# Twelve slots for landed weights in a two-layer decoder step on eight cores

## The chip, the cores and the metric

The kernel runs on the eight cores of one Trainium2 chip, each with its own program copy and its own share of the tokens. A run's time is that of its slowest core, in microseconds (us). A core has TensorE (PE) for matrix products, VectorE (DVE), ScalarE (ACT) and GpSimd (POOL) for elementwise work, and SyncE (SP), which here only issues transfers. Sixteen DMA engines per core bring data from memory.

## What is computed

One inference step of two layers of width 1024, in float32, for a prompt of 512 tokens and for 8 sampled sequences of 4 tokens. Layer 0 mixes tokens with attention in a window of 128 (12 query heads, 4 key heads, query and key norm, rotary, a learned sink per head); layer 1 with a gated convolution of three taps. Beside either stands a cross attention of 4 heads into 256 memory tokens, whose keys and values are projected from the memory (prompt) or cached (samples). Each layer ends with a squared-ReLU feed-forward of 4096. In short, for layer i:

```
h  = rms_norm(x, norm_mix[i])
z  = h @ w_in[i]                     # queries, keys, values or gates, and the cross queries
o  = concat(mixer(z), softmax(qx @ mk[i].T * scale) @ mv[i])
x  = x + o @ w_out[i]
x  = x + square(relu(rms_norm(x, norm_mlp[i]) @ w_up[i])) @ w_down[i]
```

where `mk, mv = rms_norm(mem, norm_mem[i]) @ w_mem_kv[i]`, keys normed per head. Besides `x` the step returns the new keys, values, convolution state and memory keys and values; `o_kc` is the part of the sampled sequences' self key cache that is kept.

## The kernel before

Each core has 70 rows of its own (64 prompt tokens, 4 sampled, 2 of halo) and recomputes the 128 tokens before them for keys and values. All weights pass every core: they are cut into 92 units of 128 x 2048 float32 (1 MiB), in the order in which TensorE uses them. Units 0 to 5 make keys, values and queries of layer 0, 6 to 9 the memory's keys and values of both layers, 10 to 13 the output projection, then come the feed-forward of layer 0, the convolution layer from 46 on, its output projection at 56, and the last feed-forward, 60 to 91.

A product in float32 is made of three faster ones. ScalarE copies a landed unit from its slot in `w_stage` to a rounded high part in one of 4 buffers of `w_hi` (`split_hi`, `copy` at L743); VectorE subtracts it from the landed one and writes the low part over it, in the same slot (`w_lo`, `split_lo`, L1074, and for halves L1089 and L1152). TensorE multiplies high by high, low by high and high by low (L353 to L355). Its last product of a unit raises `w_used`. SP issues all loads from one list, in order; the load of unit n waits there for `w_used` of unit n - `NSTG`, with `NSTG` = 10 slots. Where SP waits, everything behind it in the list waits.

Each engine's instructions are in a fixed order written by hand, and an engine that waits holds what is behind it. The order around the change, in time:

- SP issues tokens, halo, units, constants and the memory `memx`; behind unit 7 the cached self keys (`kT`, L306), the cached values and the masks; then unit 8, the cached cross keys of both layers (`mkT`), the cached cross values (`xvs`), and all other units.
- GpSimd clears the unused parts of `qT` and `qxT` at the start (`q_zero`).
- ScalarE squares the queries (L795), sums the squares of the memory tokens (L773), and takes the roots (L777, and L782 for heads). VectorE inverts the roots of the memory (`invert`, L1111), then sums the query heads' squares (L1193, L1195), inverts, and normalises and turns the queries (L1202 to L1208). TensorE transposes them (L585).
- GpSimd squares the memory keys (`square_memory`, L1468) into `s`, and VectorE sums them.
- TensorE makes the self scores (L554), the cross scores (L502), turns the probabilities, and ScalarE copies them to `pT` (`probs_out`, L743).
- Near 103 us GpSimd issues four outputs: `o_kv`, `o_kc`, `o_vc` and `o_m`.

In a feed-forward layer ScalarE converts units ahead and applies the squared ReLU in between (L961, L963); TensorE turns the result (L654) for the down projection, which gathers in `dn`.

Of the kernel before, what the change touches and what calls it, by code (L numbers as in the profile page):

```python
# [19 lines left out]
D = 1024  # L20
# [36 lines left out]
NSTG, NHI = 10, 4  # L57
# [29 lines left out]
def build_kernel(nc, xm, xh, mem, wst, ca, cb, kcT, vc, xkT, xv, o_y, o_kv, o_kc, o_vc, o_m, o_cv):  # L87
# [60 lines left out]
    s, _ = place("s", [128, 768], at=at)  # L148
    oT_lo, _ = place("oT_lo", [128, KC, T], f32r)
# [30 lines left out]
    with ExitStack() as ctx:  # L180
# [26 lines left out]
        out_a, out_kv, out_y = sem("out_a"), sem("out_kv"), sem("out_y")  # L207
# [75 lines left out]
        @block.sync  # L283
        def _(sp):
            def weights(n):

                if n >= NSTG:
                    sp.wait_ge(w_used, n - NSTG + 1)
                sp.dma_start(w_stage[:, n % NSTG, :], wst[n]).then_inc(w_in[n % NSTG], 16)  # L289

            sp.dma_start(x[0:T, :], xm).then_inc(ld["x"], 16)
            for j in range(2):
                w = slice(j * 2 * NW, (j + 1) * 2 * NW)
                sp.dma_start(w_stage[:, 0, w], wst[0, :, w]).then_inc(w_in[0] if j else w_first, 16)
# [24 lines left out]
            sp.wait_ge(out_y, 16 * len(Y_PARTS))  # L319
            sp.wait_ge(out_a, 16 * 5)  # L320

        @block.tensor
        def _(pe):
# [23 lines left out]
            def half_unit(out, n, hi, lo, ks, first, last, j0, j1):  # L347

                sh, sl = n % NHI, n % NSTG
                for j in range(j0, j1):  # L350
                    w = slice(j * NW, (j + 1) * NW)
                    a_hi, a_lo = hi(ks[j]), lo(ks[j])
                    pe.matmul(out, a_hi, w_hi[:, sh, w], start=(first and j == 0), stop=False)  # L353
                    pe.matmul(out, a_lo, w_hi[:, sh, w], start=False, stop=False)  # L354
                    mm = pe.matmul(out, a_hi, w_lo[:, sl, w], start=False, stop=(last and j == KU - 1))  # L355
                return mm
# [132 lines left out]
            def cross_scores(l):  # L489

                pe.wait_ge(qxT_out, l + 1)
                pe.wait_ge(mkT_out, l + 1)
                pe.wait_ge(ld["xk"], 32)
                pe.wait_ge(q_zero, 1)
                banks = [tp_take((f"sx{l}", p), (s_exp, E_X[l] + p + 1)) for p in range(2)]
                for k in range(2):
                    for part in range(2):
                        for p in range(2):  # L500
                            r = slice(64 * p, 64 * p + 64)
                            mm = pe.matmul(banks[p][0:T, k * NMEM:(k + 1) * NMEM], qxT[r, part, k, :], mkT[r, l, k, part * NMEM:(part + 1) * NMEM],  # L502
                                           start=(part == 0), stop=(part == 1))
                            if k and part:
                                mm.then_inc(tp_full, 1)
# [235 lines left out]
        def _(act):  # L741
# [3 lines left out]
            def split_hi(*units):  # L745
                for n in units:

                    act.wait_ge(w_in[n % NSTG], 16 * (n // NSTG + 1))
                    if n >= NHI:
                        act.wait_ge(w_used, n - NHI + 1)  # L750
                    gains = mem_unit(n)
                    if gains is None:
                        ins = copy(w_hi[:, n % NHI, :], w_stage[:, n % NSTG, :])
                    else:
                        for j in range(KU):
                            w = slice(j * NW, (j + 1) * NW)
                            ins = copy(w_hi[:, n % NHI, w], w_stage[:, n % NSTG, w], scale=gains[j])
# [68 lines left out]
            def mk_out(l):  # L826
                tp_wait(act, f"mkT{l}")
                copy(mkT[:, l, :, 0:NMEM], tp_bank(f"mkT{l}")[:, :].rearrange("p (c t) -> p c t", c=2)).then_inc(mkT_out, 1)
# [14 lines left out]
            for j in range(KU):  # L843
                w = slice(j * NW, (j + 1) * NW)
                act.wait_ge(w_in[0] if j >= 2 else w_first, 16)
                copy(w_hi[:, 0, w], w_stage[:, 0, w]).then_inc(w_first_hi if j + 1 < KU else w_his, 1)
# [6 lines left out]
            def halves_hi(n):  # L853
# [3 lines left out]
                for j in range(2):  # L857
                    w = slice(j * 2 * NW, (j + 1) * 2 * NW)
                    copy(w_hi[:, n % NHI, w], w_stage[:, n, w]).then_inc(w_his if j else w_half_hi, 1)
# [57 lines left out]
            cross_exps(0, 0)  # L917
            probs_out(0)
# [140 lines left out]
        def _(dve):  # L1059
# [8 lines left out]
            def split_lo(*units):  # L1068
                for n in units:

                    gains = mem_unit(n)
                    if gains is None:
                        dve.wait_ge(w_his, n + 1)
                        ins = dve.tensor_tensor(w_lo[:, n % NSTG, :], w_stage[:, n % NSTG, :], w_hi[:, n % NHI, :].bitcast(f32), ALU.subtract)  # L1074
                    else:
                        for j in range(KU):
                            w = slice(j * NW, (j + 1) * NW)
                            dve.wait_ge(*((w_mem_hi, mem_part(n, j)) if j + 1 < KU else (w_his, n + 1)))
                            ins = dve.scalar_tensor_tensor(w_lo[:, n % NSTG, w], w_stage[:, n % NSTG, w], gains[j],
                                                           w_hi[:, n % NHI, w].bitcast(f32), ALU.mult, ALU.subtract)  # L1080
# [4 lines left out]
            def half_lo(n, j):  # L1085
# [3 lines left out]
                ins = dve.tensor_tensor(w_lo[:, n % NSTG, w], w_stage[:, n % NSTG, w], w_hi[:, n % NHI, w].bitcast(f32), ALU.subtract)  # L1089
# [47 lines left out]
            for j in range(KU):  # L1137
# [3 lines left out]
                dve.tensor_tensor(w_lo[:, 0, w], w_stage[:, 0, w], w_hi[:, 0, w].bitcast(f32), ALU.subtract).then_inc(w_los if last else w_first_lo, 1)  # L1141
# [6 lines left out]
            def halves_lo(n):  # L1148
                for j in range(2):
                    w = slice(j * 2 * NW, (j + 1) * 2 * NW)  # L1150
                    dve.wait_ge(*((w_his, n + 1) if j else (w_half_hi, HALVED.index(n) + 1)))
                    dve.tensor_tensor(w_lo[:, n, w], w_stage[:, n, w], w_hi[:, n % NHI, w].bitcast(f32), ALU.subtract).then_inc(w_los if j else w_half_lo, 1)  # L1152
# [36 lines left out]
            for b in range(2):  # L1189
                invert(128, R_MEM + b)  # L1190
# [4 lines left out]
            dve.tensor_reduce(hst[0:T, 0, HC["q"] + 8:HC["q"] + 16], qsq[:, 8:16, :], AX.X, ALU.add).then_inc(h_sum, 1)  # L1195
            invert_heads("q", T, 16)
# [13 lines left out]
            def memory_lo(n, *parts):  # L1210

                for j in parts:
                    w = slice(j * NW, (j + 1) * NW)
                    dve.wait_ge(*((w_mem_hi, mem_part(n, j)) if j + 1 < KU else (w_his, n + 1)))
                    dve.scalar_tensor_tensor(w_lo[:, n % NSTG, w], w_stage[:, n % NSTG, w], mem_unit(n)[j], w_hi[:, n % NHI, w].bitcast(f32),  # L1215
# [7 lines left out]
            sum_heads("mk0", s[:, 0:512], 128, 8)  # L1223
# [213 lines left out]
        def _(pool):  # L1437
# [20 lines left out]

            def memory_parts(l):
                return zm[:, l, :, 0:256].rearrange("p b (h d) -> p b h d", d=HD), (s_late if l else s)[:, 0:512].rearrange("p (b h d) -> p b h d", b=2, d=HD)  # L1460

            def square_memory(l):
                k, sq = memory_parts(l)
                pool.wait_ge(acc_free, acc_read((f"m{l}", 1)))
                if l == 0:

                    pool.wait_ge(k_done, 2)
# [19 lines left out]

            square_memory(0)
# [15 lines left out]
            pool.dma_start(o_kc, kT[:, :, H + T + ST:KEYS]).then_inc(out_a, 16)  # L1504
# [8 lines left out]
            pool.wait_ge(out_a, 16 * 5)  # L1513
# [120 lines left out]
```

## Time and profile before

| what | value |
|---|---|
| median of 3 timed runs | 330.5 us (330.49 to 330.69) |
| the profiled execution's own time | 332.98 us |
| its span, first to last instruction, on the slowest core (core 7) | 331.2 us |
| spans of the eight cores | 327.7 to 331.2 us |
| busy: PE, DVE, ACT, POOL | 95%, 80%, 76%, 8% of the span |
| moved by DMA | 101.22 MB, mean 306 GB/s |

The profile is of one execution. Its rows give start and length in us of an instruction, the engine, the line of the kernel, what is written and read, and in brackets how long the engine was idle before it and what ended that; where no core is named it is core 7, the slowest. A line can be that of a helper that many places call; the buffers tell them apart. The execution's own time is longer than its span by 1.8 us.

### The profile page before, as it was taken

Reading aid. Unit: us, or ns where it says so; the run is one execution under the profiler, and the core shown is the slowest. Engines: PE = TensorE matmul, PEld = TensorE weight load, DVE = VectorE, ACT = ScalarE, POOL = GpSimd, SP = SyncE. Lnnn points to the kernel's source line nnn. Section 1 sums busy time; section 2 is a strip of 40 time slices with the busy share of each in tenths; the row PEclk is TensorE's granted clock in tenths of the full one; section 3 lists DMA queues with packets and bytes.
Section 4 is the critical chain, followed back from the end, with each engine's and each line's share of the span. In section 5 each row is a group of like instructions: output and inputs, shape, how many; then the busy total and the mean of one; then the engine's idle time right before and its main releaser. Section 6 shows DMA issues by size and latency. Waiting matters only on the chain.

```text
span 331.2 us, 4188 instructions; the slowest of 8 cores (327.7 to 331.2 us)
## 1 busy us (share of the span) xinstructions
PE 315.6 (95%) x1590; PEld 197.6 (60%) x1590; DVE 264.8 (80%) x271; ACT 252.4 (76%) x306; POOL 25.2 (8%) x39
## 2 busy tenths in 40 slices
PE   8799997999999999999999999899999999999975
PEld 3466685777656666666666555565566656665642
DVE  3479879886797879777978887899988797797672
ACT  3696987896787866976887798988778688677660
POOL 1020004521037000000000000100000000000000
PEclk9999999999999999999999999999999999999999
DMA  7999999993799999999999999999999999999801
GB/s 205 310 340 328 321 355 330 337 299 116 253 301 333 291 335 314 338 348 318 342 348 340 339 338 344 340 331 328 339 332 340 345 339 336 349 332 343 290 17 34
DMA packets 15891, 101.22 MB, mean 306 GB/s; under 512 B 1820, under 2 KB 3306, under 8 KB 4096
## 3 DMA queue, kind: packets, MB, share of 16 engines
q1 hardware_dynamic: 15456, 100.33, 90.6%
q0 software_dynamic: 272, 0.54, 0.4%
q8 instruction: 13, 0.21, 0.3%
q10 hardware_dynamic: 144, 0.09, 0.1%
q14 instruction: 6, 0.05, 0.0%
HBM read 100.14 MB, written 0.82 MB: 305 GB/s over the span
## 4 chain that ended last, share of the span: by engine, by line
PE 58%; DMA 15%; DVE 13%; ACT 8%; issue 3%; SPq 2%; DVEq 0%; ACTq 0%
DMA w_stage<-wst 15%; PE acc L353 10%; PE acc L355 9%; PE acc L354 9%; PE dn L353 8%; PE dn L354 8%; PE dn L355 8%; ACT w_hi L743 4%; DVE w_lo L1074 4%; DVE w_lo L1089 3%; PE tp L554 1%; PE tp L654 1%; SPq L289 1%; ACT z L743 1%; ACT p_x L810 1%
## 5 line engine op out<-in xcount | busy, mean ns | idle before, releaser
L1074 DVE TENSOR_TENSOR w_lo<-w_stage,w_hi 128x2048 fp32r<-128x2048 f32 x77 | 173.9, 2293 | 28.0 <-ACT w_hi L743 27.9
L743 ACT ACTIVATE w_hi<-w_stage 128x2048 fp32r<-128x2048 f32 (+2 forms) x94 | 166.4, 1799 | 15.3 <-DMA w_stage<-wst 10.5
L353 PE MATMUL acc<-w_hi,xT_hi 128*70 128x512 f32 (+1 forms) x192 | 77.3, 403 | 4.0 <-DVE w_lo L1074 1.1
L355 PE MATMUL acc<-w_lo,xT_hi 128*70 128x512 f32 (+1 forms) x192 | 75.6, 394 | 0.0
L354 PE MATMUL acc<-w_hi,xT_lo 128*70 128x512 f32 (+1 forms) x192 | 75.5, 393 | 0.0
L353 PE MATMUL dn<-w_hi,uT_hi 128*70 128x512 f32 (+1 forms) x128 | 50.6, 395 | 0.0
L354 PE MATMUL dn<-w_hi,uT_lo 128*70 128x512 f32 (+1 forms) x128 | 50.3, 393 | 0.0
L355 PE MATMUL dn<-w_lo,uT_hi 128*70 128x512 f32 (+1 forms) x128 | 50.3, 393 | 0.0
L353 PEld LDWEIGHTS acc<-w_hi,xT_hi 128*70 128x70 f32 (+1 forms) x192 | 26.7, 139 | 23.6 <-issue 4.2
L355 PEld LDWEIGHTS acc<-w_lo,xT_hi 128*70 128x70 f32 (+1 forms) x192 | 26.7, 139 | 17.9
L354 PEld LDWEIGHTS acc<-w_hi,xT_lo 128*70 128x70 f32 (+1 forms) x192 | 26.8, 139 | 14.6
L743 ACT ACTIVATE uT_hi<-tp 128x280 fp32r<-128x280 f32 (+1 forms) x16 | 6.4, 403 | 30.5 <-PE tp L654 30.5
L355 PEld LDWEIGHTS dn<-w_lo,uT_hi 128*70 128x70 f32 (+1 forms) x128 | 17.8, 139 | 12.0
L354 PEld LDWEIGHTS dn<-w_hi,uT_lo 128*70 128x70 f32 (+1 forms) x128 | 17.7, 139 | 11.5
L353 PEld LDWEIGHTS dn<-w_hi,uT_hi 128*70 128x70 f32 (+1 forms) x128 | 17.7, 139 | 11.5
L1089 DVE TENSOR_TENSOR w_lo<-w_stage,w_hi 128x1024 fp32r<-128x1024 f32 x14 | 16.9, 1214 | 1.1 <-ACT w_hi L743 1.1
L353 PE MATMUL acc<-w_hi,mT_hi 128*128 128x512 f32 x32 | 13.7, 428 | 0.2 <-DVE w_lo L1215 0.2
L353 PE MATMUL acc<-w_hi,oT_hi 128*70 128x512 f32 (+1 forms) x32 | 12.8, 400 | 0.3 <-DVE oT_lo L1272 0.3
L355 PE MATMUL acc<-w_lo,oT_hi 128*70 128x512 f32 (+1 forms) x32 | 12.6, 395 | 0.0
L354 PE MATMUL acc<-w_hi,oT_lo 128*70 128x512 f32 (+1 forms) x32 | 12.6, 393 | 0.0
L355 PE MATMUL acc<-w_lo,mT_hi 128*128 128x512 f32 x32 | 12.6, 393 | 0.0
L354 PE MATMUL acc<-w_hi,mT_lo 128*128 128x512 f32 x32 | 12.5, 391 | 0.0
(162 smaller groups left out, 335.3 us busy)
## 6 DMA issues: line engine op xcount, KB each, us to landing
w_stage<-wst SPq DMA_DIRECT2D x91, 1024.0 KB, 18.0
w_stage<-wst SPq DMA_DIRECT2D x2, 512.0 KB, 6.8
memx<-mem SPq DMA_DIRECT2D x1, 1024.0 KB, 20.0
xhalo<-xh SPq DMA_DIRECT2D x1, 512.0 KB, 9.8
mkT<-xkT SPq DMA_DIRECT2D x2, 256.0 KB, 17.2
xvs<-xv SPq DMA_DIRECT2D x1, 512.0 KB, 14.0
x<-xm SPq DMA_DIRECT2D x1, 280.0 KB
con_b<-cb SPq DMA_DIRECT2D x1, 192.0 KB, 15.2
```

Of the source, the lines that this page charges most:

```text
L289: sp.dma_start(w_stage[:, n % NSTG, :], wst[n]).then_inc(w_in[n % NSTG], 16)
L353: pe.matmul(out, a_hi, w_hi[:, sh, w], start=(first and j == 0), stop=False)
L354: pe.matmul(out, a_lo, w_hi[:, sh, w], start=False, stop=False)
L355: mm = pe.matmul(out, a_hi, w_lo[:, sl, w], start=False, stop=(last and j == KU - 1))
L554: mm = pe.matmul(banks[p][0:T, a:b], qT[r, int(part > 0), c, :], kT[r, kv // 2, k:k + b - a], start=(part == 0), stop=(part == 2))
L654: mm = pe.transpose(bank[:, c * rows:(c + 1) * rows], u_act[0:rows, g % 2, c * 128:(c + 1) * 128], ident[0:rows, 0:rows])
L743: return act.activation(out, in_, ACT.Copy, **kw)
L810: return act.activation(dst, src, ACT.Exp, bias=smx[0:T, 0, stat:stat + 1], scale=-1.0, accum_out=smx[0:T, 1, stat:stat + 1])
L1074: ins = dve.tensor_tensor(w_lo[:, n % NSTG, :], w_stage[:, n % NSTG, :], w_hi[:, n % NHI, :].bitcast(f32), ALU.subtract)
L1089: ins = dve.tensor_tensor(w_lo[:, n % NSTG, w], w_stage[:, n % NSTG, w], w_hi[:, n % NHI, w].bitcast(f32), ALU.subtract)
```

## The change

The number of slots, `NSTG`, goes from 10 to 12. The room (16 KB in each partition) comes from buffers that now share an address:

- `mkT`, the turned memory keys with the cached ones, is kept once for both layers. The cached keys of layer 1 are loaded after the cross scores of layer 0.
- `kT` (self keys) and `pxT` (cross probabilities) lie where `pT` (self probabilities) lies. So `o_kc`, which is read from `kT`, is issued by GpSimd as soon as the cached keys have landed, and ScalarE waits for `out_kc` ahead of the first copy to `pT`. The load of the cached keys waits for the halo's transposes.
- `xvs`, the cached cross values, lies in the second half of `memx`. Its load waits until the memory tokens have been transposed and squared, with units 12 and on behind it.
- `qT` lies where the halo's tokens and `s` lay. GpSimd clears it after the self keys are done.
- The squares of the memory keys go to `s_late` in both layers.

On VectorE the inversion of the memory's roots goes behind the two sums of the query heads' squares. The slots become one tensor each, with the same instructions on them.

```diff
-NSTG, NHI = 10, 4
+NSTG, NHI = 12, 4
...
-    w_stage, at = place("w_stage", [128, NSTG, UNIT])
-    w_lo, _ = place("w_lo", [128, NSTG, UNIT], f32r, at)
-    w_hi, _ = place("w_hi", [128, NHI, UNIT], f32r)
+    w_stage, w_lo = [], []
+    for i in range(NSTG):
+        tile, at = place(f"w_stage{i}", [128, UNIT])
+        w_stage.append(tile)
+        w_lo.append(place(f"w_lo{i}", [128, UNIT], f32r, at)[0])
+    w_hi = [place(f"w_hi{i}", [128, UNIT], f32r)[0] for i in range(NHI)]
...
+    xvs, _ = place("xvs", [128, 2, 2, NXH * HD], at=at_mem + D * 4)
...
-    qT, _ = place("qT", [128, 2, CC, T])
-    kT, _ = place("kT", [128, 2, KEYS])
...
-    mkT, _ = place("mkT", [128, 2, 2, XKEYS])
-    xvs, _ = place("xvs", [128, 2, 2, NXH * HD])
+    mkT, _ = place("mkT", [128, 2, XKEYS])
...
-    pT, _ = place("pT", [128, 2, 2, GRP * T])
-    pxT, at = place("pxT", [128, 2, 4, T])
+    pT, at = place("pT", [128, 2, 2, GRP * T])
+    pxT, _ = place("pxT", [128, 2, 4, T], at=at)
+    kT, _ = place("kT", [128, 2, KEYS], at=at)
...
+    qT, _ = place("qT", [128, 2, CC, T], at=at)
...
+            sp.wait_ge(tp_full, TP.index(("xh", 1)) + 1)
             sp.dma_start(kT[:, :, H + T:KEYS], kcT).then_inc(ld["kc"], 16)
...
             weights(8)
-            for l in range(2):
-                sp.dma_start(mkT[:, l, :, NMEM:XKEYS], xkT[:, l]).then_inc(ld["xk"], 16)
+            def cached_keys(l):
+                sp.dma_start(mkT[:, :, NMEM:XKEYS], xkT[:, l]).then_inc(ld["xk"], 16)
+
+            cached_keys(0)
+            for n in range(9, NSTG):
+                weights(n)
+
+            sp.wait_ge(n_ssq, R_MEM + 2)
+            sp.wait_ge(tp_full, TP.index(("mem", 3)) + 1)
             sp.dma_start(xvs[:, :, :, :], xv).then_inc(ld["xv"], 16)
-            for n in range(9, NU):
+            for n in range(NSTG, U_MEM[1] + 1 + NSTG):
+                weights(n)
+
+            sp.wait_ge(tp_full, TP.index(("sx0", 1)) + 1)
+            cached_keys(1)
+            for n in range(U_MEM[1] + 1 + NSTG, NU):
                 weights(n)
...
             cross_exps(0, 0)
+            act.wait_ge(out_kc, 16)
             probs_out(0)
...
             split_lo(7)
-            for b in range(2):
-                invert(128, R_MEM + b)
             qsq = q_sq[0:T, :].rearrange("p (h d) -> p h d", d=HD)
...
             dve.tensor_reduce(hst[0:T, 0, HC["q"] + 8:HC["q"] + 16], qsq[:, 8:16, :], AX.X, ALU.add).then_inc(h_sum, 1)
+            for b in range(2):
+                invert(128, R_MEM + b)
             invert_heads("q", T, 16)
...
-            pool.memset(qT[:, 0, :, 0:ST], 0.0)
-            pool.memset(qT[:, 1, :, ST:T], 0.0)
             pool.memset(qxT[:, 0, :, 0:ST], 0.0)
-            pool.memset(qxT[:, 1, :, ST:T], 0.0).then_inc(q_zero, 1)
+            pool.memset(qxT[:, 1, :, ST:T], 0.0)
...
+            pool.wait_ge(k_done, 2)
+            pool.memset(qT[:, 0, :, 0:ST], 0.0)
+            pool.memset(qT[:, 1, :, ST:T], 0.0).then_inc(q_zero, 1)
...
+            pool.wait_ge(ld["kc"], 16)
+            pool.dma_start(o_kc, kT[:, :, H + T + ST:KEYS]).then_inc(out_kc, 16)
             square_memory(0)
...
-            pool.dma_start(o_kc, kT[:, :, H + T + ST:KEYS]).then_inc(out_a, 16)
```

## Rows read from the trace of the kernel before

**Rows 1.** The page: TensorE's busy time, and DMA in 40 slices.

```profile
PE 315.6 (95%) x1590; PEld 197.6 (60%) x1590; DVE 264.8 (80%) x271; ACT 252.4 (76%) x306; POOL 25.2 (8%) x39
...
DMA  7999999993799999999999999999999999999801
```

**Rows 2.** Stages: us, busy PE, PEld, DVE, ACT, POOL, clock, DMA share, GB/s.

```profile
64.00:76.00 12.00, 11.78 (x85) 8.72 (x81) 10.67 (x16) 10.62 (x26) 3.66 (x3) 1.00 0.84 280
76.00:84.00 8.00, 8.00 (x69) 5.98 (x68) 5.22 (x8) 5.60 (x8) 1.04 (x1) 1.00 0.38 140
84.00:92.00 8.00, 8.00 (x39) 4.90 (x38) 6.22 (x7) 5.67 (x4) 0.00 (x0) 1.00 0.81 253
...
120.00:184.00 64.00, 64.00 (x299) 39.29 (x298) 52.66 (x32) 49.20 (x40) 0.00 (x0) 1.00 0.99 335
```

**Rows 3.** SP's issues of units 18 and 19: start, length, line.

```profile
62.09 0.33 SPq L289 DMA_DIRECT2D w_stage<-wst  x1
...
78.48 0.33 SPq L289 DMA_DIRECT2D w_stage<-wst  x1
```

**Rows 4.** The chain of waits, 280 to 331 us: start, length, what.

```profile
294.03 21.35 DMA w_stage<-wst
...
317.22 0.68 ACT u_act L961
```

**Rows 5.** Waits of 290 to 331 us, core 7 then core 2: total, times, longest.

```profile
PE tp L654 <- ACT u_act L963: 2.0, 1, 2.0
...
PE tp L654 <- ACT u_act L963: 1.1, 1, 1.1
```

**Rows 6.** Spans of three cores.

```profile
core 0: 328.5 us, clock 1.000
...
core 2: 330.0 us, clock 1.000
...
core 7: 331.2 us, clock 0.999
```

**Rows 7.** VectorE, then ScalarE, on core 7 around the sums of the queries.

```profile
41.27 2.73 DVE L1079 SCALAR_TENSOR_TENSOR w_lo<-w_stage,con_a,w_hi 128x512 fp32r<-128x512 f32 x4
45.27 0.35 DVE L1111 RECIPROCAL rstd<-rms 128x1 f32<-128x1 f32 x2 [1.26 <-ACT rms L777]
45.53 0.66 DVE L1193 TENSOR_REDUCE head_stats<-q_sq 70x8 f32<-70x512 f32 x1
46.12 0.67 DVE L1195 TENSOR_REDUCE head_stats<-q_sq 70x8 f32<-70x512 f32 x1
...
44.96 0.46 ACT L777 ACTIVATE rms<-ssq,con_a 128x1 f32<-128x1 f32 x2
46.82 0.31 ACT L782 ACTIVATE head_stats<-head_stats,con_a 70x16 f32<-70x16 f32 x1 [1.40 <-DVE head_stats L1195]
```

**Rows 8.** TensorE's transposes of the queries, core 7 then core 2.

```profile
51.49 0.59 PE L585 MATMUL tp<-con_a,z 70*128 70x70 f32 x6 [1.54 <-DVE z L1208]
...
50.80 0.59 PE L585 MATMUL tp<-con_a,z 70*128 70x70 f32 x6 [1.09 <-DVE z L1208]
```

**Rows 9.** GpSimd's squares of the memory keys, and VectorE beside them.

```profile
51.19 2.47 POOL L1468 TENSOR_TENSOR s<-zm 128x512 f32<-128x512 f32 x1 [29.56 <-ACT zm L743]
...
52.68 1.26 DVE L1220 TENSOR_TENSOR z<-z,head_stats 70x256 f32<-70x256 f32 x1
53.97 0.42 DVE L1221 TENSOR_TENSOR z<-z,con_b 70x256 f32<-70x256 f32 x1
```

**Rows 10.** Cached keys: issue, landing, output's landing, and the copy to `pT`.

```profile
13.38 1.96 SPq L306 DMA_DIRECT2D kT<-kcT  x1
...
kT<-kcT SPq DMA_DIRECT2D x1, 128.0 KB, 26.7
...
o_kc<-kT POOLq DMA_DIRECT2D x1, 124.0 KB, 9.0
...
68.28 0.56 ACT L743 ACTIVATE pT<-tp 128x210 f32<-128x210 f32 x2
```

More of the change, by code:

```diff
@@ L206, in build_kernel @@
         dve_ch, pool_ch = sem("dve_chain"), sem("pool_chain")
-        out_a, out_kv, out_y = sem("out_a"), sem("out_kv"), sem("out_y")
+        out_a, out_kv, out_kc, out_y = sem("out_a"), sem("out_kv"), sem("out_kc"), sem("out_y")
         EV = [(key, h) for key in ("x", "xh", "mlp0", "mix1", "mlp1") for h in range(2)]
@@ L288, in weights @@
                     sp.wait_ge(w_used, n - NSTG + 1)
-                sp.dma_start(w_stage[:, n % NSTG, :], wst[n]).then_inc(w_in[n % NSTG], 16)
+                sp.dma_start(w_stage[n % NSTG][:, :], wst[n]).then_inc(w_in[n % NSTG], 16)
             sp.dma_start(x[0:T, :], xm).then_inc(ld["x"], 16)
@@ L293, in _ @@
                 w = slice(j * 2 * NW, (j + 1) * 2 * NW)
-                sp.dma_start(w_stage[:, 0, w], wst[0, :, w]).then_inc(w_in[0] if j else w_first, 16)
+                sp.dma_start(w_stage[0][:, w], wst[0, :, w]).then_inc(w_in[0] if j else w_first, 16)
             sp.dma_start(xhalo[:, :], xh).then_inc(ld["xh"], 16)
@@ L319, in _ @@
             sp.wait_ge(out_y, 16 * len(Y_PARTS))
-            sp.wait_ge(out_a, 16 * 5)
+            sp.wait_ge(out_a, 16 * 4)
         @block.tensor
@@ L352, in half_unit @@
                     a_hi, a_lo = hi(ks[j]), lo(ks[j])
-                    pe.matmul(out, a_hi, w_hi[:, sh, w], start=(first and j == 0), stop=False)
-                    pe.matmul(out, a_lo, w_hi[:, sh, w], start=False, stop=False)
-                    mm = pe.matmul(out, a_hi, w_lo[:, sl, w], start=False, stop=(last and j == KU - 1))
+                    pe.matmul(out, a_hi, w_hi[sh][:, w], start=(first and j == 0), stop=False)
+                    pe.matmul(out, a_lo, w_hi[sh][:, w], start=False, stop=False)
+                    mm = pe.matmul(out, a_hi, w_lo[sl][:, w], start=False, stop=(last and j == KU - 1))
                 return mm
@@ L494, in cross_scores @@
                 pe.wait_ge(mkT_out, l + 1)
-                pe.wait_ge(ld["xk"], 32)
+                pe.wait_ge(ld["xk"], 16 * (l + 1))
                 pe.wait_ge(q_zero, 1)
@@ L501, in cross_scores @@
                             r = slice(64 * p, 64 * p + 64)
-                            mm = pe.matmul(banks[p][0:T, k * NMEM:(k + 1) * NMEM], qxT[r, part, k, :], mkT[r, l, k, part * NMEM:(part + 1) * NMEM],
+                            mm = pe.matmul(banks[p][0:T, k * NMEM:(k + 1) * NMEM], qxT[r, part, k, :], mkT[r, k, part * NMEM:(part + 1) * NMEM],
                                            start=(part == 0), stop=(part == 1))
@@ L752, in split_hi @@
                     if gains is None:
-                        ins = copy(w_hi[:, n % NHI, :], w_stage[:, n % NSTG, :])
+                        ins = copy(w_hi[n % NHI][:, :], w_stage[n % NSTG][:, :])
                     else:
@@ L756, in split_hi @@
                             w = slice(j * NW, (j + 1) * NW)
-                            ins = copy(w_hi[:, n % NHI, w], w_stage[:, n % NSTG, w], scale=gains[j])
+                            ins = copy(w_hi[n % NHI][:, w], w_stage[n % NSTG][:, w], scale=gains[j])
                             if j + 1 < KU:
@@ L827, in mk_out @@
                 tp_wait(act, f"mkT{l}")
-                copy(mkT[:, l, :, 0:NMEM], tp_bank(f"mkT{l}")[:, :].rearrange("p (c t) -> p c t", c=2)).then_inc(mkT_out, 1)
+                copy(mkT[:, :, 0:NMEM], tp_bank(f"mkT{l}")[:, :].rearrange("p (c t) -> p c t", c=2)).then_inc(mkT_out, 1)
             def probs_out(kv):
@@ L845, in _ @@
                 act.wait_ge(w_in[0] if j >= 2 else w_first, 16)
-                copy(w_hi[:, 0, w], w_stage[:, 0, w]).then_inc(w_first_hi if j + 1 < KU else w_his, 1)
+                copy(w_hi[0][:, w], w_stage[0][:, w]).then_inc(w_first_hi if j + 1 < KU else w_his, 1)
             sum_squares(x[0:T, :], T, R_MAIN)
@@ L858, in halves_hi @@
                     w = slice(j * 2 * NW, (j + 1) * 2 * NW)
-                    copy(w_hi[:, n % NHI, w], w_stage[:, n, w]).then_inc(w_his if j else w_half_hi, 1)
+                    copy(w_hi[n % NHI][:, w], w_stage[n][:, w]).then_inc(w_his if j else w_half_hi, 1)
             halo_hi(0)
@@ L1078, in split_lo @@
                             dve.wait_ge(*((w_mem_hi, mem_part(n, j)) if j + 1 < KU else (w_his, n + 1)))
-                            ins = dve.scalar_tensor_tensor(w_lo[:, n % NSTG, w], w_stage[:, n % NSTG, w], gains[j],
-                                                           w_hi[:, n % NHI, w].bitcast(f32), ALU.mult, ALU.subtract)
+                            ins = dve.scalar_tensor_tensor(w_lo[n % NSTG][:, w], w_stage[n % NSTG][:, w], gains[j],
+                                                           w_hi[n % NHI][:, w].bitcast(f32), ALU.mult, ALU.subtract)
                             if j + 1 < KU:
@@ L1088, in half_lo @@
                 dve.wait_ge(w_his, n + 1)
-                ins = dve.tensor_tensor(w_lo[:, n % NSTG, w], w_stage[:, n % NSTG, w], w_hi[:, n % NHI, w].bitcast(f32), ALU.subtract)
+                ins = dve.tensor_tensor(w_lo[n % NSTG][:, w], w_stage[n % NSTG][:, w], w_hi[n % NHI][:, w].bitcast(f32), ALU.subtract)
                 if j:
@@ L1140, in _ @@
                 dve.wait_ge(*((w_his, 1) if last else (w_first_hi, j + 1)))
-                dve.tensor_tensor(w_lo[:, 0, w], w_stage[:, 0, w], w_hi[:, 0, w].bitcast(f32), ALU.subtract).then_inc(w_los if last else w_first_lo, 1)
+                dve.tensor_tensor(w_lo[0][:, w], w_stage[0][:, w], w_hi[0][:, w].bitcast(f32), ALU.subtract).then_inc(w_los if last else w_first_lo, 1)
             for h in range(2):
@@ L1222, in _ @@
             memory_lo(8, 2, 3)
-            sum_heads("mk0", s[:, 0:512], 128, 8)
+            sum_heads("mk0", s_late[:, :], 128, 8)
             invert_heads("mk0", 128, 8)
@@ L1465, in square_memory @@
                 if l == 0:
-                    pool.wait_ge(k_done, 2)
+                    pool.wait_ge(n_ssq, R_MEM + 2)
                 pool.tensor_tensor(sq, k, k, ALU.mult).then_inc(h_sq, 1)
@@ L1512, in _ @@
                 pool.dma_start(o_cv[2 * i:2 * i + 2], z[r:r + 2, 0:1536].rearrange("p (i two c) -> p i two c", two=2, c=256)[:, :, 1, :]).then_inc(out_a, 16)
-            pool.wait_ge(out_a, 16 * 5)
+            pool.wait_ge(out_a, 16 * 4)
 def kernel(**inputs):
```

8 lines of the change are left out of this document (4 added, 4 removed).

## The prediction, made before the changed kernel was run

> **What bounds the kernel now.** I read the page first, for what is full over time. TensorE's row says 95% busy, and the DMA row of the 40 slices stands at 9 nearly throughout, with one hole about a quarter of the way in and a fall at the end [rows 1]. So two things are nearly full, and the question is which ends last in which stage. The table by stages answers it [rows 2]. In the first feed-forward layer (120 to 184 us) TensorE has 64.00 of 64 us: it sets the pace there, although DMA is at 0.99. In 64 to 76, 76 to 84 and 84 to 92 us DMA has 0.84, 0.38 and 0.81: the stream starves in the attention stage for 12 x 0.16 + 8 x 0.62 + 8 x 0.19 = 8.4 us. Why it starves stands in the issue rows of SP [rows 3]: one unit goes out at 62.09 us, the next only at 78.48. Issue n waits for the use of unit n - 10, so ten slots were full and TensorE, busy with attention, freed none.
>
> What that starving costs later is at the end. The chain of waits enters a transfer at 294.03 us that lasts 21.35 us, then ScalarE's squared ReLU at 317.22 [rows 4]. ScalarE converts units in order, so a unit that lands late holds the ReLU queued behind it, and TensorE waits: 2.0 us on core 7 and 1.1 us on core 2 [rows 5]. Core 0, which has no such wait, ends at 328.5 against 330.0 and 331.2 us [rows 6]. So the stream is the bound only in the last 25 us and only on some cores; for the rest it is spare.
>
> The third place is the start of attention. VectorE idles 1.26 us at 45.27 us waiting for the square root of the memory sums, although the two reductions of the queries behind it need only squares made before; ScalarE then idles 1.40 us for those reductions [rows 7], and TensorE 1.54 us for the queries they lead to, on core 2 1.09 [rows 8].
>
> **The change, part by part.** *Twelve slots.* Units 20 and 21 now go where 18 and 19 go today, at 62.09 and 78.48 us. Two units more are two units of stream: at 335 GB/s [rows 2] one unit of 1.049 MB takes 3.13 us, so the stream is 6.3 us ahead from there on, less than the 8.4 us of starving, so the slots pay in full. After 92 us it is fed as now. That lead removes the end stall if it exceeds the stall plus whatever TensorE itself gets ahead: 2.0 + 1.4 = 3.4 us at most. It does, with 2.9 us to spare. The gain is therefore not 6.3 but the stall: 2.0 us on core 7, 1.1 on core 2, 0 on core 0.
>
> The bound above would be the whole 6.3 us, if the stream set the end. The full TensorE of [rows 2] excludes it: a unit that lands earlier waits longer in its slot.
>
> *The moved reciprocals.* The two `invert(128, R_MEM + b)` go behind the reductions. ScalarE's square roots of the memory sums end at 44.96 + 0.46 = 45.42 us. VectorE is free at 41.27 + 2.73 = 44.00; two reductions take 1.25 us (from 45.53 to 46.12 + 0.67), so they end at 45.25, inside the time ScalarE is still busy. The query root starts at 45.45 in place of 46.82 us [rows 7]: 1.37 us less. The reciprocals (0.35 us for both) fit beside the root (0.31). TensorE can take up only its idle time: 1.54 us on core 7, so 1.37 there; 1.09 on core 2, and I take 1.0 there [rows 8]. From below the gain is 0, if another engine is late just behind. I take 1.2.
>
> The nearest candidate for that is GpSimd. Its squares of the memory keys run 2.47 us at 51.19, and in them a VectorE multiply of 70x256 takes 1.26 us where the next one, of the same shape, takes 0.42 [rows 9]. The squares still wait for ScalarE's read of the memory panel, so they move less than VectorE does and may meet another instruction. Bounds: 0.84 us lost again, or 0.84 us gained; I take 0, since one such meeting is in the row already. The Trainium skill (SBUF — State Buffer, Who interferes with whom) says that a VectorE instruction with two SBUF inputs contends with a GpSimd instruction that reads SBUF; the row agrees, 1.26 against 0.42 us.
>
> *The moves at no cost, with their cover.* The self keys' load now waits for the halo's turn. Cover: fourteen transfers are issued ahead of it. Gone, it would delay only cached keys, needed at the first score. The cross values' load waits for the memory sums (45 us), and units 12 to 20 stand behind it on SP. Cover: units 9 to 11 ahead of them, 9.4 us of stream, and the full ring: the starving shows that all ten slots held landed units, so 8.4 us of lateness in this stage costs nothing. The second layer's cached keys wait on SP for the first cross scores, behind unit 20, and unit 21 waits behind them; it could not go before 78 us anyway. GpSimd clears `qT` after the self keys are done, and issues `o_kc` before the squares: it idles 29.56 us ahead of them [rows 9]. ScalarE's copies and VectorE's subtractions are the same instructions on separately named slots: 0. One output fewer at 104 us, one more at 41.
>
> *The one new wait on the path.* The self keys share room with the turned probabilities, so ScalarE waits for `o_kc` to have landed ahead of the copy at 68.28 us. `o_kc` reads the cached keys, which land 26.7 us after their issue at 13.4, so at 40; it took 9.0 us [rows 10], giving 50. The cover is 18 us, 17 after the shift. Gone, each us of lateness is a us of attention, because the exponentials, the probabilities and the values are queued behind that wait.
>
> **Sum.** On the profiled execution: core 7, 331.2 - 1.4 - 2.0 = 327.8; core 2, 330.0 - 1.0 - 1.1 = 327.9; core 0, 328.5 - 1.4 = 327.1 us. The slowest comes to 327.9, so 3.3 less, and the execution's own time from 332.98 to 329.7 (1.8 us lie outside the span).
>
> The timed runs are 330.5, 2.48 below that execution. How much of the end stall they hold is unknown. If all of it: 330.5 - 3.3 = 327.2. If the same 1.8 us lie outside their span, it is 328.7, below even the slowest core without its stall (331.2 - 2.0 = 329.2), so none: 330.5 - 1.2 = 329.3. The second lies nearer to the rows of core 0 [rows 6]; I take 0.7 of the 2.0 us. **330.5 - 1.2 - 0.7 = 328.6 us.**
>
> **Rivals.**
> 1. *Both terms whole* (0.17): timed runs have the stall of core 7. For it: both of the slowest cores wait at the end [rows 5]. Against: the 2.48 us. 327.2 us.
> 2. *The slots do nothing that is timed and the early queries are absorbed* (0.20): the queries arrive earlier, but TensorE's memory panels, ScalarE's reads or GpSimd's squares are late next. For it: TensorE is busy up to 49.95 us (51.49 - 1.54), and the 1.09 us of idle on core 2 are all it can give [rows 8]. Against: VectorE's own line from the queries to the first scores has no other wait. 329.8 to 330.5 us.
> 3. *Slower* (0.07): the wait for `o_kc`. For it: the cached keys took 26.7 us behind the full stream. Against: GpSimd's own queue took 9.0 beside the same stream [rows 10]. It decides once the landing takes over 27 us; over 29 us the gain is gone, and 31 us give about 332.6. The Trainium skill (SBUF — State Buffer, SBUF: two separate sides) speaks for it: GpSimd writes the descriptors of its own transfers, and can't while VectorE holds the port that they share. By that rule this transfer could be late; the row, beside a working VectorE, has 9.0 us.
> 4. *The stream is the bound throughout* (0.02): 330.5 - 6.3 = 324.2 us. Against: [rows 2], TensorE at 64.00 of 64.
>
> The forecast has 0.50, from 328.0 to 329.6. A last 0.04 is for a collision that I don't see, split between no change and slower.
>
> **Chances and range.** A measurement of this kernel tells about 0.2%, 0.7 us, from no change. Faster: 0.50 + 0.17 + 0.02, and 0.06 of rival 2 (its lower end), 0.75. Same: 0.14 of rival 2 and 0.02, 0.16. Slower: 0.07 + 0.02, 0.09. The range 327.0 to 330.0 takes the forecast, rival 1 and the lower part of rival 2.
>
> **What would show it.** Slots right: SP has issued two units more by 62 us, DMA's share in 76 to 84 us rises from 0.38 to over 0.9, and no core's TensorE waits for the ReLU at the end. If it still does, the lead was lost on the way. Reciprocals right: no idle of VectorE ahead of the reductions, the query root at 45.5 us, TensorE's query turn about 1 to 1.4 us earlier with no idle, and the first feed-forward layer as much earlier. If the turn is earlier and the layer isn't, it was absorbed (rival 2). `o_kc` right: landing before 55 us and no ScalarE idle at 67 us. Wrong altogether: a longer stretch from 50 to 84 us.

## The result, and the profile after

| | before | after |
|---|---|---|
| median of the timed runs | 330.6 us (330.49 to 330.83) | 328.76 us (328.69 to 328.94) |
| ratio, 95% interval | | 0.9931 [0.9905, 0.9957] |
| the profiled execution: own time, span | 332.98, 331.2 us | 328.69, 326.9 us |

The forecast was 328.6 us. Seven executions of the experiments below (347.8 to 365.0 us), in which the cores of one die showed a lower granted clock, are left out of all times. The time outside the span is 1.8 us in both profiled executions, so the timed runs of before had a span of about 328.7: the profiled one, with its wait of 2.0 us at the end, was unusually long. The gain is 1.84 us, and a ratio of 1 lies outside the interval, although the two spans differ by 4.3.

The page of the changed kernel answers [rows 1]: TensorE's busy time, and DMA in 40 slices.

```profile
PE 313.9 (96%) x1590; PEld 197.6 (60%) x1590; DVE 264.3 (81%) x271; ACT 251.4 (77%) x306; POOL 24.3 (7%) x39
...
DMA  7999999999999999999999999999999999999101
```

The hole in DMA's row is gone. By stages, as [rows 2] (length, busy time and count of each engine, granted clock, DMA share, GB/s), on core 1, the slowest:

```profile
64.00:76.00 12.00, 11.75 (x83) 8.94 (x82) 10.12 (x12) 9.63 (x22) 2.32 (x2) 1.00 1.01 347
76.00:84.00 8.00, 8.00 (x62) 5.59 (x62) 4.57 (x7) 6.35 (x7) 1.04 (x1) 1.00 0.99 314
84.00:92.00 8.00, 8.00 (x42) 4.97 (x41) 7.41 (x9) 6.21 (x4) 0.00 (x0) 1.00 1.01 342
```

0.84, 0.38 and 0.81 became 1.01, 0.99 and 1.01; in 76 to 84 us the eight cores had 0.38 to 0.51 before and 0.97 to 1.01 now. SP's issues (start, length) show the two slots: unit 20 goes out where unit 18 did [rows 3], unit 21 where 19 did.

```profile
60.08 0.33 SPq L292 DMA_DIRECT2D w_stage<-wst  x1
...
76.48 0.33 SPq L292 DMA_DIRECT2D w_stage<-wst  x1
```

At the end nothing waits for a transfer. This is ScalarE's only wait from 240 us to the end (total, times, longest), here of core 7 and alike on the other cores: it waits for TensorE. TensorE's wait for the squared ReLU [rows 5], before on five of the eight cores (0.9 to 2.0 us), is on none.

```profile
ACT uT_hi L759 <- PE tp L670: 17.2, 8, 2.5
```

At the start of attention, VectorE and then ScalarE on core 1, which answer to [rows 7] (start, length, instruction, and idle time before it):

```profile
43.26 0.67 DVE L1208 TENSOR_REDUCE head_stats<-q_sq 70x8 f32<-70x512 f32 x1
43.85 0.67 DVE L1210 TENSOR_REDUCE head_stats<-q_sq 70x8 f32<-70x512 f32 x1
44.86 0.35 DVE L1128 RECIPROCAL rstd<-rms 128x1 f32<-128x1 f32 x2 [0.33 <-ACT rms L793]
45.25 0.25 DVE L1146 RECIPROCAL head_stats<-head_stats 70x16 f32<-70x16 f32 x1
...
44.54 0.47 ACT L793 ACTIVATE rms<-ssq,con_a 128x1 f32<-128x1 f32 x2
44.92 0.30 ACT L798 ACTIVATE head_stats<-head_stats,con_a 70x16 f32<-70x16 f32 x1
```

The reductions start without idle, and the query root follows the memory roots at once: it starts 0.38 us behind them, where it was 1.86 (46.82 - 44.96). That is 1.48 us. TensorE comes to the queries out of a running matmul; the idle of [rows 8] is gone:

```profile
49.64 0.39 PE L371 MATMUL acc<-w_lo,mT_hi 128*128 128x512 f32 x1
49.87 0.35 PE L601 MATMUL tp<-con_a,z 70*128 70x70 f32 x3
```

And the early output of the cached keys, GpSimd's squares with the two VectorE multiplies beside them ([rows 9]), and the copy that waits for the output ([rows 10]):

```profile
38.43 0.85 POOL L1508 DMA_DIRECT2D o_kc<-kT  x1 [6.90 <-DMA kT<-kcT]
50.85 1.23 POOL L1487 TENSOR_TENSOR s_late<-zm 128x512 f32<-128x512 f32 x1 [11.57 <-ACT zm L759]
...
50.77 0.42 DVE L1237 TENSOR_TENSOR z<-z,head_stats 70x256 f32<-70x256 f32 x1
51.22 1.15 DVE L1238 TENSOR_TENSOR z<-z,con_b 70x256 f32<-70x256 f32 x1
...
o_kc<-kT POOLq DMA_DIRECT2D x1, 124.0 KB, 7.5
...
66.27 0.56 ACT L759 ACTIVATE pT<-tp 128x210 f32<-128x210 f32 x2
```

The output landed at 38.43 + 7.5 = 45.9 us, 20 us before it is needed. The meeting with GpSimd moved from the first multiply to the second (1.26 and 0.42 before, 0.42 and 1.15 now). The Trainium skill (SBUF — State Buffer, Who interferes with whom) has VectorE contending with GpSimd's reads when both its inputs lie in SBUF. The rows agree: in both traces the slow multiply is the one that starts while the squares run.

### The profile page after: what moved, and what is told of

It is laid out like the page before. It is cut to its first block, busy times and chain, and to the rows that moved or that the text cites. A ratio compares the mean times of both kernels' runs of the same rounds, so it can differ in the third digit from the quotient of the medians.

```text
span 326.9 us, 4190 instructions; the slowest of 8 cores (325.3 to 326.9 us)
## 1 busy us (share of the span) xinstructions
PE 313.9 (96%) x1590; PEld 197.6 (60%) x1590; DVE 264.3 (81%) x271; ACT 251.4 (77%) x306; POOL 24.3 (7%) x39
## 4 chain that ended last, share of the span: by engine, by line
PE 70%; DVE 14%; ACT 6%; DMA 6%; issue 2%; SPq 1%; DVEq 0%; ACTq 0%
PE acc L369 13%; PE acc L370 12%; PE acc L371 12%; PE dn L369 9%; PE dn L370 9%; PE dn L371 9%; DMA w_stage<-wst 6%; DVE w_lo L1091 5%; ACT w_hi L759 4%; DVE w_lo L1106 3%; PE tp L670 1%; PE tp L570 1%; DVE w_lo L1169 1%; ACT p_x L826 1%; DVE xT_lo L1117 1%
## 5 line engine op out<-in xcount | busy, mean ns | idle before, releaser
L369 PEld LDWEIGHTS dn<-w_hi,uT_hi 128*70 128x70 f32 (+1 forms) x128 | 17.7, 139 | 11.6
```

The costliest lines, as they stand in the source:

```text
L369: pe.matmul(out, a_hi, w_hi[sh][:, w], start=(first and j == 0), stop=False)
```

## The experiments

They ran in three sessions, each on a chip of its own: the first four kernels, then eight slots, the late output and the early queries, then the three repeated parts. The kernel before took 331.5 to 331.7 us in them (medians). A step that serves below as a ruler: the time from TensorE's last matmul on unit 7 (the last of the first layer's memory units ahead of the queries) to its last on unit 8. Between them lie the query turn and most of the scores.

**The reciprocals alone.** The kernel before, with this edit only:

```diff
             split_lo(7)
-            for b in range(2):
-                invert(128, R_MEM + b)
             qsq = q_sq[0:T, :].rearrange("p (h d) -> p h d", d=HD)
...
             dve.tensor_reduce(hst[0:T, 0, HC["q"] + 8:HC["q"] + 16], ...)
+            for b in range(2):
+                invert(128, R_MEM + b)
             invert_heads("q", T, 16)
```

> The kernel before with one edit, the two reciprocals of the memory behind the sums of the queries; ten slots, nothing else moved. Theory A (the two traces compared): all of the attention gain is this edit, 1.6 to 1.75 us, and the timed runs of before hold hardly any end stall, so the ratio is 0.9947 to 0.9952, about the whole change. Theory B (the prediction's sizes): 1.2 us, 0.9964. Theory C: the moved loads, not this edit, brought the queries forward; ratio 1.000.

Measured: 329.84 us, ratio 0.9949 [0.9925, 0.9973], the ratio of Theory A. The ruler went from 11.6 us on five cores (11.9 to 12.2 on the others) to 10.0 on most (10.3 and 10.4 on two). On core 2, where the prediction let TensorE take 1.0 us at most, it went from 11.66 to 10.01, so 1.65. TensorE's rows show how 1.09 us of idle can give 1.5. First before, core 2; the query turn of [rows 8] lies between these two:

```profile
49.33 0.39 PE L355 MATMUL acc<-w_lo,mT_hi 128*128 128x512 f32 x1
...
51.55 0.47 PE L353 MATMUL acc<-w_hi,mT_hi 128*128 128x512 f32 x1 [0.16 <-DVE w_lo L1215]
```

and with the reciprocals moved, core 2:

```profile
48.75 0.39 PE L355 MATMUL acc<-w_lo,mT_hi 128*128 128x512 f32 x1
48.98 0.54 PE L585 MATMUL tp<-con_a,z 70*128 70x70 f32 x6
49.46 0.47 PE L353 MATMUL acc<-w_hi,mT_hi 128*128 128x512 f32 x1
```

From the start of the matmul ahead of the turn to the start of the one behind it: 2.22 us before, 0.71 now. The idle column counts from the modelled end of the matmul before (0.39 us), but a matmul that needn't wait starts 0.23 us after the start of its predecessor, inside that time. So 0.16 us of overlap came back as well, and the small wait for the memory units behind the turn (0.16) went too; the rest of the 1.65 is the turn itself, now overlapped, and 0.13 us at the next turn.

**The slots and the moves, without the reciprocals.** The changed kernel with its two `invert` lines back ahead of the reductions.

> The changed kernel with the two reciprocals back ahead of the sums: twelve slots and all moves alone. Theory A: 0 to 0.3 us faster than before, 0.999 to 1.000; DMA no longer starves near 80 us, VectorE idles 1.26 us ahead of the sums again, no ReLU wait at the end. Theory B: 0.7 us, 0.998. Theory C: the whole 1.8 us, 0.9945.

Measured: 331.6 us, ratio 0.9989 [0.9967, 1.001]. The ruler stays at 11.6, and no core waits for the ReLU in the profiled execution. DMA is as full as after (core 4):

```profile
76.00:84.00 8.00, 8.00 (x68) 6.00 (x67) 4.70 (x8) 6.38 (x8) 1.04 (x1) 1.00 1.03 330
```

So the starving is gone, and the interval does not tell a gain from none.

**Ten slots.** The changed kernel with `NSTG = 10`.

> The changed kernel with ten slots: moves and reciprocals without the two slots. Theory A: as the reciprocals alone, 0.995, as the moves cost nothing; DMA starves near 80 us as before, and units land just in time at the end on some cores. Theory B: 0.9964. If the moves cost something that the slots pay back, over 0.996 and slower than the reciprocals alone.

Measured: 328.95 us, ratio 0.9915 [0.9887, 0.9943], faster than either theory has it. DMA's share on core 4 is 0.95 already (0.81 to 0.96 on the eight):

```profile
76.00:84.00 8.00, 8.00 (x54) 5.17 (x51) 4.92 (x5) 6.29 (x6) 0.76 (x1) 1.00 0.95 304
```

That is no earlier stream. The 786 KB of cross keys and values (512 KB and 256 KB in the page's issues) no longer stand ahead of unit 9, but with ten slots unit 10 and all behind it wait on SP for the memory sums (unit 10 goes out at 44.1 us on core 0, in place of 35.6), and a new hole opens there. First the reciprocals alone, then ten slots, both core 0 (last column GB/s):

```profile
44.00:48.00 4.00, 4.00 (x20) 3.28 (x19) 3.81 (x8) 3.08 (x7) 0.00 (x0) 1.00 1.02 335
104.00:120.00 16.00, 16.00 (x76) 9.85 (x75) 13.04 (x8) 12.00 (x10) 0.00 (x0) 1.00 1.01 317
```

```profile
44.00:48.00 4.00, 4.00 (x20) 3.26 (x19) 3.81 (x8) 3.07 (x7) 0.00 (x0) 1.00 0.66 152
104.00:120.00 16.00, 16.00 (x77) 9.85 (x76) 13.04 (x8) 11.93 (x10) 0.00 (x0) 1.00 1.01 334
```

In the mean of the eight cores the ten-slot kernel moves 1.0 MB less in 44 to 64 us and 1.1 MB more in 64 to 92, so that by 92 us it has moved 27.8 MB, no more than the reciprocals alone (27.8 and 27.6 in their two profiles). Twelve slots have moved 29.0 MB. What the moves bring with ten slots comes later: in 104 to 120 us the stream runs at 331 GB/s in place of 308 and 312, and with the loads alone at 329 in place of 312. There GpSimd issues three outputs instead of four, as `o_kc` went out at 38 us. That fits, but no run moves `o_kc` alone.

**The changed kernel beside them.**

> The changed kernel as it is, once more, beside the three others on the same chip. Every theory: 0.9944, and the difference to the reciprocals alone is what the slots and moves are worth: A 0 to 0.3 us, B 0.7 us.

Measured: 328.85 us, ratio 0.9908 [0.9883, 0.9933]; in time twelve slots are not told from ten. Theory A's reason falls with it: it had the reciprocals as about the whole change.

**The parts again.** The lowest times of the reciprocals alone and of the whole change agreed (328.34 and 328.37), their medians did not, so both ran once more, with a third kernel: the later loads and shared rooms alone, with ten slots and the reciprocals where they were.

> The kernel before with only the two reciprocals of the memory behind the reductions, a second time, to tell it from the whole change. Theory (the reciprocals alone gain what TensorE idled between the uses of units 7 and 8, 1.6 us on every core, and what the rest of the change adds is a reserve that only some executions need): the fastest executions agree with the changed kernel's, 328.3 to 328.5 us, but the slowest core waits for the squared ReLU at the end in about half of them, so that the median is 0.7 to 1.2 us above the changed kernel's. Rival (the difference seen the first time, 329.84 against 328.85, was chance): medians within 0.3 us.

> The change without the moved reciprocals and with ten slots: the later loads and shared rooms alone. Theory (the 786 KB of cross keys and values that no longer stand ahead of unit 9 bring the stream forward by 2.3 us at most, so that most cores lose the wait at the end): the use of unit 7 to that of unit 8 takes 11.6 us as before, DMA's share in 76 to 84 us is about 0.9, and the median is 0.2 to 0.8 us under the kernel before. Rival (the reserve comes from the slots, not from the loads): DMA's share in 76 to 84 us stays under 0.6 and the time is that of the kernel before.

> The changed kernel once more, on the chip of the other two. Theory: 328.7 to 328.9 us, no wait for the ReLU at the end on any core, 10.0 us from the use of unit 7 to that of unit 8. Rival: as the reciprocals alone.

Measured: reciprocals alone 330.37 us, 0.996 [0.9939, 0.998]; loads alone 330.72 us, 0.9976 [0.9955, 0.9997]; the whole 328.85 us, 0.9912 [0.9887, 0.9936]. The gap of the first to the whole, 1.0 the first time, is 1.5 now, so it is hardly chance; but the fastest execution of the reciprocals alone took 329.43 us this time, not the 328.3 to 328.5 expected. In the profiled execution of the reciprocals alone TensorE waits for the ReLU on three cores, longest on core 5. DMA's share in 76 to 84 us is this there, and does not order the cores: core 7 has 0.43 and no wait.

```profile
PE tp L654 <- ACT u_act L963: 1.6, 1, 1.6
```

```profile
76.00:84.00 8.00, 8.00 (x60) 5.46 (x58) 4.86 (x6) 6.25 (x7) 1.04 (x1) 1.00 0.65 231
```

With the loads alone no core shows that wait, though the share only rose to 0.72 at most (core 4), less than the 0.9 expected, and by 92 us the stream has moved no more than before (27.2 and 27.1 MB, means):

```profile
76.00:84.00 8.00, 8.00 (x69) 6.04 (x68) 4.97 (x8) 6.10 (x8) 1.04 (x1) 1.00 0.72 259
```

Over all executions compared in the three sessions (the sets of a kernel taken together):

| kernel | executions | mean span of all cores | mean of the slowest core | no core at a clock of 0.995 or less: executions, median time |
|---|---|---|---|---|
| before | 53 | 328.59 us | 329.92 us | 31, 331.3 us |
| loads alone, ten slots | 12 | 328.12 | 328.96 | 10, 330.7 |
| loads and twelve slots | 9 | 328.09 | 329.32 | 4, 330.6 |
| reciprocals alone | 24 | 326.94 | 328.43 | 19, 329.9 |
| reciprocals and loads, ten slots | 6 | 326.28 | 327.08 | 6, 329.0 |
| the whole change | 12 | 326.30 | 326.92 | 10, 328.8 |

On the mean core the parts add up: reciprocals -1.65, loads -0.47 or -0.66, slots eleven and twelve 0. On the slowest core, which is what is timed, the reciprocals give 1.49 alone, and the loads another 1.35 behind them. The stream got ahead with TensorE (with the reciprocals alone the last unit lands 3.6 and 2.2 us earlier in the two profiles), but not enough to end the wait on every core.

The last column was chosen after the result. It leaves out executions in which a core's mean granted clock was 0.995 or less, which is what a drop to 0.50 for some 3.4 us makes. Such drops hit 22 of 53 executions of the kernel before. Some may come of the waits, as on core 5 of the loads alone (below), but in two profiles one came at 10 to 15 us, long before the query wait. Without them the loads, with or without the two slots, are worth 0.6 to 0.7 us alone and 0.9 to 1.1 behind the reciprocals.

**Eight slots.** The changed kernel with `NSTG = 8`; its second loop of loads then begins at unit 9.

> The changed kernel with eight slots in place of twelve; all else of the change stays. Theory (the slots only fill a reserve; TensorE sets the time while the reserve lasts): with ten slots DMA is busy 0.94 or more in 64 to 92 us and the last units are converted 2.0 to 4.2 us after they land, where 1.9 is the least that shows no waiting, so the reserve at the end is 0.1 to 2.3 us. Two slots fewer take two units, 2 x 3.13 = 6.3 us, so the stream must starve by some 6 us more in 76 to 92 us and TensorE wait 4 to 6 us in the last layers: 333 to 335 us, slower than the kernel before. Rival (the number of slots is worth nothing because TensorE sets the pace everywhere, as ten and twelve suggest): within 0.3% of the changed kernel, 328.9 us.

Measured: 337.29 us, ratio 1.0161 [1.0134, 1.0188], so 8.4 us above the changed kernel, beyond the 4 to 6. The cores tell two losses apart. Core 4 spans 331.4 us, 5.1 above the changed kernel's mean core: its ring starves (0.68 in 76 to 84 us), TensorE waits for the ReLU in two places, and behind the second wait the granted clock is 0.66 and 0.50 in 318 to 320 and 320 to 322 us.

```profile
76.00:84.00 8.00, 8.00 (x55) 5.35 (x55) 4.84 (x6) 6.29 (x7) 1.04 (x1) 1.00 0.68 221
```

```profile
PE tp L670 <- ACT u_act L980: 3.1, 2, 2.1
```

Core 1, 335.9 us, lost 4.3 us more in the ruler (14.35). That is the edit's own doing: with eight slots, unit 9 has to be issued behind SP's wait for the memory sums and behind the cross values. SP on core 1, then TensorE's wait of 50 to 64 us there and the granted clock behind it, which makes the rest of the 4.3:

```profile
44.16 0.34 SPq L323 DMA_DIRECT2D xvs<-xv  x1
44.55 5.34 SPq L292 DMA_DIRECT2D w_stage<-wst  x7
```

```profile
PE tp L570 <- ACT qxT L759: 2.6, 1, 2.6
```

```profile
58.00:60.00 2.00, 2.00 (x8) 1.08 (x9) 0.15 (x2) 1.69 (x8) 1.42 (x3) 0.50 0.94 283
60.00:62.00 2.00, 2.00 (x25) 1.81 (x22) 0.89 (x5) 0.43 (x2) 0.00 (x0) 0.69 1.01 320
```

So the number of slots isn't without worth. Two fewer than ten empty the reserve, as far as core 4 shows it apart from the late unit 9; two more than ten add to one that the median doesn't need.

**The cached keys' output late.** GpSimd issues it behind its second scaling of probabilities.

```diff
-            pool.wait_ge(ld["kc"], 16)
-            pool.dma_start(o_kc, kT[:, :, H + T + ST:KEYS]).then_inc(out_kc, 16)
             square_memory(0)
...
                 normalise(p_s, kv * GRP, GRP, SEEN, kv * GRP, kv // 2, s_p)
+                if kv == 1:
+                    pool.wait_ge(ld["kc"], 16)
+                    pool.dma_start(o_kc, kT[:, :, H + T + ST:KEYS]).then_inc(out_kc, 16)
```

> The changed kernel with the output of the cached keys issued by GpSimd behind its second scaling of probabilities, at about 63.4 us in place of 38.4. It took 7.5 us from issue to landing, so it lands at about 71, where ScalarE's first turned probabilities are copied at 66.3 us. Theory (the price of the prediction's third rival): ScalarE waits 4.6 us there, the exponentials, the conversions and the values behind it wait too, and the time rises by 3.5 to 5 us, to 332 to 334. Rival: TensorE has the memory panels to work on meanwhile, and the wait is absorbed: under 1 us.

Measured: 344.51 us, ratio 1.0367 [1.0336, 1.0398], 15.7 us above the changed kernel, where 3.5 to 5 were expected. ScalarE waited for the landing and TensorE for ScalarE. Core 0, where the transfer took 11.0 us:

```profile
ACT pT L759 <- DMA o_kc<-kT: 8.0, 1, 8.0
...
PE dn L590 <- ACT pT L759: 7.4, 1, 7.4
```

Core 0 spans 342.9 us, 16.6 above the changed kernel's mean core, for 7.4 us of TensorE's idle. The stages of core 0 show the rest in the column of the granted clock (behind the five engines):

```profile
66.00:68.00 2.00, 0.49 (x3) 0.06 (x1) 2.00 (x2) 0.00 (x0) 0.00 (x0) 1.00 1.07 342
70.00:74.00 4.00, 0.08 (x1) 0.08 (x2) 0.00 (x0) 0.71 (x3) 0.00 (x0) 0.50 0.75 215
74.00:92.00 18.00, 18.00 (x86) 13.49 (x87) 6.91 (x8) 9.53 (x17) 1.04 (x1) 0.50 0.58 195
...
96.00:98.00 2.00, 2.00 (x10) 1.18 (x9) 0.68 (x2) 0.66 (x1) 0.00 (x0) 1.00 0.00 0
```

The clock fell to its lower level (1.2 GHz) while TensorE stood still, and stayed there for 18 us and more of uninterrupted work. On core 1 (o_kc in 8.1 us) TensorE waited 4.5 us, the clock was back by 78 us, and the span is 332.3:

```profile
72.00:76.00 4.00, 4.00 (x18) 2.88 (x17) 2.73 (x2) 4.00 (x6) 0.00 (x0) 0.50 0.93 317
76.00:78.00 2.00, 2.00 (x17) 1.45 (x16) 1.92 (x1) 0.96 (x4) 0.00 (x0) 0.97 1.06 340
```

On six of the eight cores the clock was still at 0.50 at 90 us. So the wait is not absorbed, and its price is 1.3 (6.0 / 4.5) to 2.2 (16.6 / 7.4) us for each us of TensorE's idle.

The same happens on a smaller scale in the query wait that the reciprocals took away. In the loads alone, core 5 waited 1.4 us there, as others did (1.1 on core 4), but its clock fell, its ruler took 13.35 instead of 11.6, and it was the slowest core of that execution:

```profile
50.00:51.00 1.00, 0.22 (x3) 0.23 (x4) 1.00 (x2) 0.40 (x1) 0.51 (x1) 1.00 1.27 360
52.00:55.00 3.00, 3.00 (x8) 2.27 (x8) 2.96 (x6) 2.43 (x4) 0.95 (x1) 0.50 1.00 292
56.00:57.00 1.00, 1.00 (x16) 0.73 (x16) 0.20 (x1) 0.98 (x2) 0.84 (x3) 1.00 0.92 287
```

**The queries earlier still.** The changed kernel with the reductions ahead of `split_lo(7)`, the query root ahead of the memory sums, and the memory's reciprocals behind `q_done`.

> The changed kernel with the queries served earlier still: VectorE's two reductions ahead of the subtraction of unit 7, ScalarE's root of the queries ahead of the memory sums, VectorE's reciprocals of the memory behind the queries' turn. The queries' reciprocal can then start at about 44.6 in place of 45.25 us. Theory (TensorE has taken all of its idle there, 10.0 us from the use of unit 7 to that of unit 8, and has become the bound of this stretch): no gain, within 0.2 us of the changed kernel. Rival (VectorE's line of multiplies still sets it): 0.6 us faster, and the 10.0 becomes 9.4.

Measured: 328.7 us, ratio 0.9903 [0.9884, 0.9923], against 328.85 for the changed kernel. VectorE reached the query reciprocal at 44.57 us, 0.68 earlier than after:

```profile
44.57 0.24 DVE L1146 RECIPROCAL head_stats<-head_stats 70x16 f32<-70x16 f32 x1
```

The ruler went from 10.0 to 9.9, not to 9.4. TensorE had no idle left to give back.

## Why the prediction came out

**The bound, and where it is.** Borne out: the starving of 64 to 92 us cost time only as a wait at the end and only on some cores; filling it moved nothing else (between the ruler's end and the last feed-forward units the two kernels take the same time within 0.3 us on every core).

**Moved reciprocals, -1.2 us.** The mechanism is right, the size too small: 1.65 us on the mean core. Root and reductions went as worked out (1.48 us, forecast 1.37). The step that failed is the cap: "TensorE can take up only its idle time ... on core 2, and I take 1.0 there". The idle column understated what this wait cost TensorE, and core 2 gave 1.65.

**Slots, -0.7 us.** The end stall went, as said. The lead has about the size worked out: in the profiled executions the last unit landed at 307.7 us in place of 315.3 (means of the eight cores), 6.0 earlier beyond the 1.65 by which TensorE itself came sooner, forecast 6.3. But it is not the slots' alone. With ten slots the last unit landed at 311.2 already, and with twelve, in the same session, at 308.9: the two slots gave 2.3 us, not 6.3. That "the slots pay in full" is a step that missed, and "the moves at no cost" is the other: they were priced only for what they might lose, and brought 0.5 to 0.7 us on the mean core. The term put at nothing is most likely "One output fewer at 104 us, one more at 41", as the stream gains just there; that cause is not shown apart. Slots eleven and twelve do work as described, two units more by 62 us, and their 2.3 us of reserve gives nothing that can be measured in time.

**How much of the stall is timed.** The prediction chose between all of it and none, from the 1.8 us outside the span, and put 0.7. In the runs of the result, 1.84 less the 1.65 of the reciprocals leaves 0.2, near the lower bound; in the experiments, where the kernel before took 331.5 to 331.7, the loads and slots give 1.0 to 1.5 behind the reciprocals, and the whole change 2.6 to 2.9. Why the kernel before was 0.9 to 1.1 us faster in the runs of the result, with the changed kernel the same, stays open; a rarer stall at the end or rarer drops of the clock would do it. That the total came within 0.2 us of the forecast is luck in part: one term was too small and another too large, and against the kernel before of the experiments it would have been 0.7 to 1.0 short. The prediction also said that the lead must cover the stall and what TensorE gets ahead, 2.0 + 1.4. The second part didn't show: with the reciprocals alone the units landed earlier too, and the end wait was on three cores and none, before on five.

**GpSimd's squares, 0.** Right: the two multiplies took 1.68 us before and 1.57 after.

**The new wait.** Right: landed at 45.9, forecast 50. Its price in the third rival, one us for each us, was too low; the clock more than doubled it on core 0. The Trainium skill (SBUF — State Buffer, SBUF: two separate sides) would have GpSimd's transfer late beside a VectorE that holds their shared port; issued at 38.4 us it took 7.5 us, and 8.1 and 11.0 when issued at 62 us, and the runs do not tell such a hold-up from a wait behind the full stream.

**The rivals.** The first (both terms whole, 327.2) and the second (329.8 to 330.5) didn't come in the runs of the result, though the 2.6 to 2.9 us of the experiments are near the first's 3.3; the fourth is excluded: with twelve slots the last unit lands 2.3 us earlier than with ten (308.9 against 311.2 us, means of eight cores), and the time is the same. What was not tried: twelve slots without the moves, as the room for them comes from the moves, and the earlier `o_kc` by itself.

## What to carry to other kernels

A buffer that starves is worth only the wait that it ends in, so look for that wait first. A fuller stretch of the stream need not be an earlier stream: count what has moved by its end, or when the units land, as ten slots filled one hole by opening another. What a change moves out of the stream's way belongs in the sum as a possible gain, not only as a risk. And idle before TensorE can understate a wait: here 1.09 us of idle hid 1.65.

## What the runs showed of the hardware

- TensorE's idle can cost over twice itself: 7.4 us of standing still (late output, core 0) were followed by more than 18 us of busy work at 0.50 of the clock, 4.5 us (core 1) by some 5 us of it, 2.6 us (eight slots, core 1) by about 3.4 us, and once 1.4 us (loads alone, core 5) by about 3.5 us. The query wait of 1.54 us on core 7 before left its clock at 1.00.
- Matmuls of 512 columns start 0.23 us apart with no wait between them at a clock of 1.00, while their rows are 0.39 us long, so a row of idle hides 0.16 us of lost overlap.
- A busy share of 1.00 doesn't tell how much DMA moves: in 104 to 120 us it stood for 312 GB/s before and for 336 after (means of the eight cores).
- The spread of the times was smallest with the largest reserve: 3.2 us over 53 executions of the kernel before, 4.4 over 24 with the reciprocals alone, 1.2 over 12 of the changed kernel (328.37 to 329.61). Without the executions of a lowered clock it is 2.1, 3.3 and 0.9.
